# Weight buffers that are loaded, split and released in halves in a decoder layer

**Profile.** The page is one execution under the profiler, slowest core; times in us unless marked ns, Lnnn a source line. Parts: engine busy times, 40 slices in busy tenths (PEclk is TensorE's granted clock), DMA queues, the critical chain, the costliest instruction groups (busy, mean ns, idle before and its releaser), DMA issues.

```text
span 1796.1 us, 33174 instructions
## 1 busy us (share of the span) xinstructions
PE 1743.2 (97%) x13610; PEld 1615.1 (90%) x13610; DVE 880.3 (49%) x1379; ACT 684.3 (38%) x822; POOL 162.7 (9%) x271
## 2 busy tenths in 40 slices
PE   7888999998999999999999999999999999999997
PEld 3558888888999998889998899999999999999997
DVE  2233336654665655455783344444444444444566
ACT  1122226664444444323463333333333333333334
POOL 0001312203232411100000000000000000000001
PEclk9989999999999999999999999999999999999999
DMA  9998767656454546775546654434455444443542
GB/s 356 357 396 297 275 250 299 269 211 248 165 200 147 205 165 261 292 317 208 184 189 254 281 198 159 170 141 156 169 179 182 170 159 170 159 161 129 169 159 95
DMA packets 63747, 384.00 MB, mean 214 GB/s; under 512 B 9341, under 2 KB 9725, under 8 KB 27678
## 3 DMA queue, kind: packets, MB, share of 16 engines
q1 hardware_dynamic: 52848, 349.80, 52.1%
q0 software_dynamic: 10208, 32.32, 5.5%
q10 hardware_dynamic: 590, 0.44, 0.1%
HBM read 373.48 MB, written 9.03 MB: 213 GB/s over the span
## 4 chain that ended last, share of the span: by engine, by line
PE 86%; DMA 7%; DVE 3%; ACT 3%; issue 1%; POOL 0%; SPq 0%; POOLq 0%; ACTq 0%; DVEq 0%
PE bank L691 24%; PE bank L693 24%; PE bank L692 24%; DMA raw<-in_w_units 6%; PE bank L698 4%; PE bank L735 2%; DVE wlo L368 2%; PE bank L715 1%; ACT whi L361 1%; PE bank L859 1%; PE bank L982 1%; DMA mgate<-mg 1%; PE bank L895 1%; ACT z L1473 0%; PE bank L926 0%
## 5 line engine op out<-in xcount | busy, mean ns | idle before, releaser
L691 PE MATMUL bank<-xhi,wlo 128*128 128x288 f32 x2544 | 759.6, 299 | 11.0 <-DVE wlo L368 5.8
L692 PE MATMUL bank<-xlo,whi 128*128 128x288 f32 x2544 | 751.8, 296 | 0.0
L693 PE MATMUL bank<-xhi,whi 128*128 128x288 f32 x2544 | 749.7, 295 | 0.0
L368 DVE TENSOR_TENSOR wlo<-raw,whi 128x2048 fp32r<-128x2048 f32 (+2 forms) x234 | 491.1, 2099 | 457.9 <-ACT whi L361 455.6
L361 ACT CAST whi<-raw 128x2048 fp32r<-128x2048 f32 (+2 forms) x234 | 409.4, 1750 | 421.4 <-PE bank L693 298.6
L691 PEld LDWEIGHTS bank<-xhi,wlo 128*128 128x128 f32 x2544 | 478.1, 188 | 26.0 <-issue 20.4
L693 PEld LDWEIGHTS bank<-xhi,whi 128*128 128x128 f32 x2544 | 480.4, 189 | 0.0
L692 PEld LDWEIGHTS bank<-xlo,whi 128*128 128x128 f32 x2544 | 479.0, 188 | 0.5
L693 PE MATMUL bank<-hhi,whi 128*128 128x288 f32 x704 | 208.8, 297 | 0.0
L691 PE MATMUL bank<-hhi,wlo 128*128 128x288 f32 x704 | 208.4, 296 | 0.2 <-DVE wlo L368 0.2
L692 PE MATMUL bank<-hlo,whi 128*128 128x288 f32 x704 | 205.3, 292 | 0.0
(11 more groups left out here) (333 smaller groups left out, 1704.7 us busy)
## 6 DMA issues: line engine op xcount, KB each, us to landing
raw<-in_w_units SPq DMA_DIRECT2D x278, 1024.0 KB, 5.7
raw<-in_w_ffn_out_units SPq DMA_DIRECT2D x64, 704.0 KB, 4.0
raw<-in_w_units SPq DMA_DIRECT2D x8, 896.0 KB, 8.4
mgate<-mg POOLq DMA_DIRECT2D x32, 144.0 KB, 2.6
mgl<-mgate POOLq DMA_DIRECT2D x16, 288.0 KB, 6.3
bz<-relrow POOLq DMA_DIRECT2D x16, 192.0 KB, 3.4
xt<-in_x SPq DMA_DIRECT2D x8, 288.0 KB, 6.4
z<-in_x POOLq DMA_DIRECT2D x4, 576.0 KB, 8.8
```

Source lines behind the costliest of these rows:

```text
L368: nc.vector.tensor_tensor(wlo[e][:, 0:size], raw[:, s, 0:size], f32(whi[e][:, 0:size]), ALU.subtract).then_inc(raw_used[s], 1)
L691: pe.matmul(acc, wt[1][:, w], x[0][:, c, :], start=start, stop=False)
L692: pe.matmul(acc, wt[0][:, w], x[1][:, c, :], start=False, stop=False)
L693: return pe.matmul(acc, wt[0][:, w], x[0][:, c, :], start=False, stop=stop)
```

**Old kernel.**

| | before |
|---|---|
| median of 3 runs | 1800.41 us (1796.89 to 1801.31) |
| the profiled execution's own time | 1797.79 us |
| its span, first to last instruction | 1796.1 us |
| mean granted TensorE clock | 0.985 |
| TensorE busy, products / weight loads | 97% / 90% |
| VectorE / ScalarE / GpSimd busy | 49% / 38% / 9% |
| DMA, mean over the span | 384 MB, 214 GB/s |
| first 130 us: DMA busy share, rate | 0.94, 370 GB/s |
| 1130 to 1796 us: DMA busy share, rate | 0.45, 157 GB/s |

**Reference program.**

```
def trunk_layer(x, c, attend, conv_buf, h0, lp):
    ada = silu(c) @ lp['w_ada'] + lp['b_ada']              # 2048 -> 6 * 2048
    sh1, sc1, g1, sh2, sc2, g2 = split(ada, 6)
    mix, states = mixer(x * (1 + sc1) + sh1, ...)
    x = layer_norm(ALPHA * x + (1 + g1) * mix, ...)
    gt, up = split((x * (1 + sc2) + sh2) @ lp['w_ffn_in'], 2)   # 2048 -> 2 * 5632
    f = (silu(gt) * up) @ lp['w_ffn_out']                       # 5632 -> 2048
    return layer_norm(ALPHA * x + (1 + g2) * f, ...), states

def mixer(h, attend, conv_buf, h0, lp):
    proj = h @ lp['w_in'] + lp['b_in']       # queries, keys and values, gates, RNN inputs, merge gates
    o_attn = attend(q, kvc, kvs, kvw, gates) @ lp['w_attn_o']   # three attention branches
    xc = causal_conv(r_x, ...); hs = rg_lru(xc, ...)
    o_rnn = (hs * gelu(r_y)) @ lp['w_rnn_o']
    return (g_attn * o_attn + g_rnn * o_rnn) @ lp['w_out'], ...
```

**Patch.** Each unit is cut in two column halves. Each half has its own semaphores, is loaded by its own transfer, and is cast, subtracted and released by itself. The second half always lies at column 1024 of its slot. TensorE waits for the first half before a unit and for the second at the unit's middle; for A units it waits and releases after each two of the four products. Two separate functions for unit 19 and for the INIT loads go into the common ones.

```
+        SPOT = UNIT // 2
+        def halved(size):
+            cut = (size // P + 1) // 2 * P
+            return [(0, slice(0, cut), slice(0, cut)), (1, slice(cut, size), slice(SPOT, SPOT + size - cut))]

         def split_hi(act, st_, i, j, size=UNIT):
             s, k = st_.rawG(i, j)
             e = (st_.g0 + j) % 2
-            act.wait_ge(raw_in[s], k * 16 + 16)
             after(act, unit_done, st_.g(i, j) - 1)
-            nc.scalar.copy(whi[e][:, 0:size], raw[:, s, 0:size]).then_inc(hi_done, 1)
+            for h, part, spot in halved(size):
+                act.wait_ge(raw_in[s][h], k * 16 + 16)
+                nc.scalar.copy(whi[e][:, part], raw[:, s, spot]).then_inc(hi_done[h], 1)
         def split_lo(dve, st_, i, j, size=UNIT):
...
-            dve.wait_ge(hi_done, st_.g(i, j) + 1)
-            nc.vector.tensor_tensor(wlo[e][:, 0:size], raw[:, s, 0:size], f32(whi[e][:, 0:size]),
-                                    ALU.subtract).then_inc(raw_used[s], 1)
+            for h, part, spot in halved(size):
+                dve.wait_ge(hi_done[h], st_.g(i, j) + 1)
+                nc.vector.tensor_tensor(wlo[e][:, part], raw[:, s, spot], f32(whi[e][:, part]),
+                                        ALU.subtract).then_inc(raw_used[s][h], 1)
...
             def load(st_, i, pos, first=False):
                 s, k = st_.raw(i, pos)
-                if not first:
-                    sp.wait_ge(raw_used[s], k)
...
-                    sp.dma_start(raw[:, s], a["w_units"][r]).then_inc(raw_in[s], 16)
+                    rows, size = a["w_units"][r], UNIT
...
+                for h, part, spot in halved(size):
+                    if not first:
+                        sp.wait_ge(raw_used[s][h], k)
+                    sp.dma_start(raw[:, s, spot], rows[:, part]).then_inc(raw_in[s][h], 16)
...
             def g_unit(st_, i, j, kin, parts, ready=None):
...
-                pe.wait_ge(raw_used[s], k + 1)
-                three((whi[e], wlo[e]), kin, parts, ready).then_inc(unit_done, 1)
+                chunks = KS if kin == KS else DC
+                pe.wait_ge(raw_used[s][0], k + 1)
+                def arrived(kk):
+                    if ready:
+                        ready(kk)
+                    if kk == (chunks + 1) // 2:
+                        pe.wait_ge(raw_used[s][1], k + 1)
+                three((whi[e], wlo[e]), kin, parts, arrived).then_inc(unit_done, 1)
...
             def a_units(st_, i, us):
                 for u in us:
                     s, k = st_.raw(i, st_.A[u])
-                    pe.wait_ge(raw_in[s], k * 16 + 16)
                     for q in range(4):
+                        if q % 2 == 0:
+                            pe.wait_ge(raw_in[s][q // 2], k * 16 + 16)
                         ins = pe.matmul(bank[6][32 * q:32 * q + 32, :], condp[:, 4 * q + u % 4, :],
                                         raw[:, s, q * 512:(q + 1) * 512], start=u % 4 == 0, stop=u % 4 == 3)
-                    ins.then_inc(raw_used[s], 1)
+                        if q % 2:
+                            ins.then_inc(raw_used[s][q // 2], 1)
...
                     if g == 0:
                         pe.wait_ge(mod_lo, q + 1)
+                    if p == 0:
                         s, k = INIT.rawG(0, q)
-                        pe.wait_ge(raw_used[s], k + 1)
+                        pe.wait_ge(raw_used[s][c], k + 1)
```

More of the change, by code:

```diff
@@ L305, in build @@
         s2.close()
-        raw_in = [sem(f"raw_in{s}") for s in range(RAW_SLOTS)]
-        raw_used = [sem(f"raw_used{s}") for s in range(RAW_SLOTS)]
-        hi_done = sem("hi_done")
+        raw_in = [[sem(f"raw_in{s}_{h}") for h in range(2)] for s in range(RAW_SLOTS)]
+        raw_used = [[sem(f"raw_used{s}_{h}") for h in range(2)] for s in range(RAW_SLOTS)]
+        hi_done = [sem("hi_done0"), sem("hi_done1")]
         unit_done = sem("unit_done")
@@ L346, in build @@
         h_hi, h_lo = sem("h_hi"), sem("h_lo")
-        ln_last, half_lo = sem("ln_last"), sem("half_lo")
+        ln_last = sem("ln_last")
         stored, y_out = sem("stored"), sem("y_out")
@@ L387, in split_hi_n, with split_lo_n @@
             s, k = raw_of(n)
-            act.wait_ge(raw_in[s], k * 16 + 16)
             user = last_user[n] if n in last_user else min(n - 2, 11)
             act.wait_ge(unit_done, OUT.g0 + user + 1)
-            nc.scalar.copy(w_of(n)[0][:], raw[:, s]).then_inc(hi_done, 1)
-        def split_lo_n(dve, n):
+            for h, part, spot in halved(UNIT):
+                act.wait_ge(raw_in[s][h], k * 16 + 16)
+                nc.scalar.copy(w_of(n)[0][:, part], raw[:, s, spot]).then_inc(hi_done[h], 1)
+        def split_lo_n(dve, n, hs=(0, 1)):
             s, k = raw_of(n)
-            dve.wait_ge(hi_done, OUT.g0 + n + 1)
-            nc.vector.tensor_tensor(w_of(n)[1][:], raw[:, s], f32(w_of(n)[0][:]), ALU.subtract).then_inc(raw_used[s], 1)
+            for h, part, spot in halved(UNIT):
+                if h in hs:
+                    dve.wait_ge(hi_done[h], OUT.g0 + n + 1)
+                    nc.vector.tensor_tensor(w_of(n)[1][:, part], raw[:, s, spot], f32(w_of(n)[0][:, part]),
+                                            ALU.subtract).then_inc(raw_used[s][h], 1)
         AHEAD = [[n + 1] for n in range(12)] + [[13, 14], [15, 16], [17, 18], [19]]
@@ L452, in load @@
                 s, k = st_.raw(i, pos)
-                if not first:
-                    sp.wait_ge(raw_used[s], k)
                 if st_ in FOUT:
                     r = i * st_.U + (pos + st_.n * st_.U * FOUT.index(st_))
-                    sp.dma_start(raw[:, s, 0:KUNIT], a["w_ffn_out_units"][r]).then_inc(raw_in[s], 16)
+                    rows, size = a["w_ffn_out_units"][r], KUNIT
                 else:
@@ L460, in load @@
                     r = i * st_.U + (r0 + pos)
-                    sp.dma_start(raw[:, s], a["w_units"][r]).then_inc(raw_in[s], 16)
+                    rows, size = a["w_units"][r], UNIT
+                if st_ is INIT and pos not in INIT.A:
+                    size = EARLY * 2 * P
+                for h, part, spot in halved(size):
+                    if not first:
+                        sp.wait_ge(raw_used[s][h], k)
+                    sp.dma_start(raw[:, s, spot], rows[:, part]).then_inc(raw_in[s][h], 16)
             sp.dma_start(cond[:], a["cond"]).then_inc(c_in, 16)
@@ L469, in _ @@
                     sp.dma_start(xt[:, 2 * q:2 * q + 2, :], a["x"][:, 2 * q:2 * q + 2, :]).then_inc(x_in[q % 2], 16)
-                    s, k = INIT.raw(0, pos)
-                    sp.wait_ge(raw_used[s], k)
-                    sp.dma_start(raw[:, s, 0:EARLY * 2 * P], a["w_units"][pos][:, 0:EARLY * 2 * P]).then_inc(raw_in[s], 16)
+                    load(INIT, 0, pos)
             for st_ in (QS, KVS, RNN, MRG, CMB, OUT, FIRST, NEXT, FIN[0], FOUT[0], FIN[1], FOUT[1]):
@@ L1028, in out_unit, with arrived @@
                 pe.wait_ge(acc_free[b], (OUT.g0 + n) // 2)
-                pe.wait_ge(raw_used[s], k + 1)
-                three(w_of(n), DC, [(b, 0, *X, 0, True, True)], ready).then_inc(unit_done, 1)
+                pe.wait_ge(raw_used[s][0], k + 1)
+                def arrived(kk):
+                    if ready:
+                        ready(kk)
+                    if kk == DC // 2:
+                        pe.wait_ge(raw_used[s][1], k + 1)
+                three(w_of(n), DC, [(b, 0, *X, 0, True, True)], arrived).then_inc(unit_done, 1)
             for n in range(16):
@@ L1078, in _ @@
                 s, k = raw_of(16 + u)
-                pe.wait_ge(raw_used[s], k + 1)
-            pe.wait_ge(half_lo, 1)
+                pe.wait_ge(raw_used[s][0], k + 1)
+                pe.wait_ge(raw_used[s][1], k + 1)
+            s, k = raw_of(19)
+            pe.wait_ge(raw_used[s][0], k + 1)
             pe.wait_ge(acc_free[last], (FIRST.g0 + 1 - last) // 2)
@@ L1160, in a_copy @@
                 after(act, ada_t, i * (len(st_.A) // 4) + (st_.a0 // 4 + m))
-                act.wait_ge(raw_used[s], k + 1)
+                act.wait_ge(raw_used[s][1], k + 1)
                 nc.scalar.copy(adp[:].rearrange("p e n -> p (e n)"), bank[6][:]).then_inc(ada_cp, 1)
@@ L1918, in mod_sample @@
                 v.tensor_tensor(new, new, bc(ada[:, 3 * DC + c:3 * DC + c + size, 1:NSEQ], DEC_S), ALU.add).then_inc(mod_f, 1)
[L1920 to L1926, removed]
             norm_dve(0)
             center(*PIECES[0])
-            split_lo_half(0)
+            split_lo_n(dve, 19, (0,))
             scaled(0, *PIECES[0])
@@ L1938, in _ @@
                 if q == 3:
-                    split_lo_half(1)
+                    split_lo_n(dve, 19, (1,))
             split_lo_n(dve, 20)
```

**Predicted.** TensorE's own stream was taken as the bound over most of the span, with DMA engines full in the first 130 us. 1800.4 - 7 (waits for low halves) + 1 (opening stage, net) = 1794 us, range 1783 to 1806.

**Effect.** Change in run time: -1.1%.

| | before | after |
|---|---|---|
| median | 1800.04 us (1796.89 to 1801.31, 4 runs) | 1778.53 us (1776.51 to 1781.76, 4 runs) |
| ratio to before | 1 | 0.9885 (0.9865 to 0.9905) |
| profiled execution, its span | 1797.79, 1796.1 us | 1779.20, 1777.5 us |
| mean granted TensorE clock | 0.985 | 0.989 |
| first 130 us: DMA busy share, rate | 0.94, 370 GB/s | 0.99, 373 GB/s |

A forecast was written before the change was run, and what follows sets the result against it.

The forecast's parts named there:

- The step that failed: TensorE's waits for low halves (10.9 us) and for weight loads (13.4 us): the change acts on these 24.3 us, little else.
- The term for the low halves: TensorE's waits for a unit's subtraction, 8 places: starting on the first split half takes 7 of the 10.9 us.
- Waits in the middle of a unit cost nothing: At a unit's middle, TensorE's added waits are already met and leave no gap between products: counted as nothing.
- The opening stage, 12 us of packets against as much from finer release, 1 us net: First 130 us, DMA engines full: some 5,000 more packets cost 12 us, finer release fills gaps; 1 us net loss.
- The cost per packet: On the large DMA queues: about 38 ns for a packet of no size, estimated by a line through two queues.
- The waits for loads of the products that use weights straight from their raw slots: TensorE's waits for weight loads in the condition products: 13.4 us in 11 places, among those the change acts on.

**Why the prediction was wrong.**

**The direction and the main mechanism held.** The kernel became faster, 1800.0 to 1778.5 us, mainly because the cast and the subtraction of a unit are done in halves and TensorE starts on the first half. With that part alone, and loads left whole, the kernel took 1781.4 us, where the kernel before, measured along with it, took 1796.1: a ratio of 0.9916, some seven tenths of the gain. With all of the change but a wait for the whole unit before its first product it took 1787.4 us, 0.9944: about 10.6 us of the whole change, half of it, hang on the early start (7.7 of 19.0 us by the starts of the products in the two traces). That variant brought the waits of TensorE for low halves back to 9.8 us in 8 places; the whole change has 3.8 us in 3, the kernel before 10.9 in 8. What it still gains over the kernel before is not taken apart by any run: its opening stage was 2.2 us shorter, the stall behind a store of merge gates was gone, and cast and subtraction of the two halves overlap.

**The step that failed: that the change acts on two rows of the list of TensorE's waits, those for low halves and for weight loads, and on little else.** The term for the low halves was right: 7 of 10.9 us were taken, and the row shrank by 7.1. Three things put at nothing, or at a small loss, made up the rest of the 19.0 us by which TensorE's last unit product came earlier.

- The other rows of the list. All rows for unit products behind the opening stage went from 16.7 to 4.5 us, by 12.2. The largest that had been passed over is 3.6 us in which TensorE waited for an accumulator that ScalarE was to free once a store of merge gates had landed. The starts of the products themselves say about the same: gaps of over 0.27 us before a unit product fell from 33.8 to 20.4 us, by 13.4, of which 12.7 are time over the full-clock step.
- The slow products behind a stall. After each of the four longest stalls of the kernel before (starts 4.4, 3.9, 3.1 and 3.0 us apart) the granted clock was at its lower level, 1.2 GHz (0.50 in each of these stretches), for 3.4 us, and products stepped by 0.24 us instead of 0.13; one such stretch of 14 products costs 14 x 0.11 = 1.5 us. After the change one such stretch stands behind a stall, a gap of 2.2 us at another unit; a gap of 2.3 us was followed by none. Together the slow steps shrank by 4.7 us. The entry for the throttled time in the section "Terms" of the Trainium skill's page "TensorE: Matmul & The Clock Gate" puts the penalty at that time multiplied by one minus the clock's ratio, by which 3.4 us at half rate would cost an estimated 1.7 us; the traces agree within 0.2 us. The length of the stall alone does not say whether such a stretch follows: in the traces of the two kernels and the four variants it followed each of the six stalls of 3.9 us or more before a unit product behind the opening stage, but only six of the 15 between 2.1 and 3.3 us. So some of the 4.7 us may be the luck of one execution; but the mean granted clock was 0.989 to 0.993 in the four executions of the changed kernel and 0.985 to 0.989 in eight of the kernel before.
- The opening stage, 1.5 us shorter where 1 us longer had been counted.

The sum from the traces is 12.7 us in gaps, 4.7 in slow steps and 1.5 in the opening stage, where a gain of 7 and a loss of 1 had been written.

**Waits in the middle of a unit cost nothing:** held. Through the FFN, where TensorE is never short of work, the change is 0.8 us to the better in some 640, and it is the same 0.8 us in the kernel that waits for the whole unit and so has no such waits there.

**The opening stage, 12 us of packets against as much from finer release, 1 us net:** the net held within 2.5 us (1.5 us faster). The price is real: with halved loads alone the opening took 11.8 us more, and over the first 130 us the DMA engines moved 342 GB/s at a busy share of 0.94 where whole loads moved 370. The cost per packet was put too high. In the whole run, 16 engines were busy 52.1% of 1796.1 us before and 56.9% of 1777.5 us after on the queue of the weights; the 1,211 us more are 24 ns for each of the 50,400 further packets, not 38. The gain has two sources: use in halves brings the stage from +11.8 to +1.1 us, the early release to -1.5, at a busy share of 0.99. The Trainium skill's page "DMA: Bandwidth & Descriptors" asks in "Rules for kernel authors" for at least 1 MiB a transfer where bandwidth counts. The 342 GB/s of transfers of 512 KB in that stretch agree; the whole change, with transfers of the same size, moved 373 GB/s there, at a busy share of 0.99.

**The waits for loads of the products that use weights straight from their raw slots** fell from 13.4 to 9.6 us. They lie in the opening stage, whose whole gain was 1.5 us; no run took them by themselves.

**Open.** Why the merge gate's store landed after 8.5 us instead of 12.9, which ended a stall of 3.9 us, is not settled. It took 8.8 us in the kernel that waits for the whole unit, which like the whole change gives half a slot back early, and 9.8 with halved splits alone, 11.2 with halved loads alone and 11.5 with the slot given back whole. The two kernels with the early release have the two shortest, but each figure is of one execution, and halved splits alone shortened it too. That the halved loads add something to the halved splits rests on 0.9885 against 0.9916, whose intervals overlap; with halved loads but the slot given back whole the ratio was 0.9917.

**What to carry to other kernels.**

Where one unit must pass load, cast and subtraction before a product can start, cut the steps between the load and the product first, and let the consumer start on the first piece. Cutting the loads alone lost 1.8% here; with the pieces used and given back one by one it added 0.3% to the gain, which is within the noise. Read every row of the list of waits, not only those of the engine that the change touches, and add the slow products behind a stall, which the list does not show. The starts of the same product in both kernels give both.

**What the runs showed of the hardware.**

A transfer's size mattered to the queue even at rows of 4 KB: half as long rows cost 24 ns for each further packet (5,600 of the 50,400 are packets under 512 B), 8% more engine time per MB (46.3 against 42.8 us, from the queue's busy shares of 52.1% before and 56.9% after over 349.8 MB). A half's cast took 1.04 us where the whole unit's took 1.90, its subtraction 1.23 where the whole took 2.29. Over the run ScalarE's casts were busy 434.2 us against 409.4 and VectorE's subtractions 510.0 against 491.1, for 234 units, so halving cost about 0.1 us a unit on either engine.
